# Weight chunks in HBM as two blocks of 4 KB rows, in a kernel that streams 218 MB of weights per core

### Which function is being tuned?

```python
xn = rms_norm(x, norm_mix)
qa, ka, va, oa, if_pre, qb, kb, vb, gates = split(xn @ w_in)
h_a = rms_norm(mlstm(qa, ka, va, if_pre)) * sigmoid(oa)
h_b = moba_attention(rms_norm(qb), rms_norm(kb), vb)
g = sigmoid(gates)
merged = g[..., :2048] * (h_a @ w_branch_a) + g[..., 2048:] * (h_b @ w_branch_b)
x = x + merged @ w_out
x = x + square(relu(rms_norm(x) @ w_up)) @ w_down
```

### What was edited?

The host stores each chunk as two blocks, each of 128 rows of 1024 floats (4 KB). The first block has the left half of every partition's row, the second block the right half, 512 KB further on. A load reads one 4 KB row from each block for each partition, and writes the same 8 KB of the slot as before. The last chunk's two loads read one block each. SBUF, the order of the chunks, the semaphores and all other engines are as they were.

```diff
-    w_front = nc.dram_tensor("w_front", [N_FRONT, P, CHUNK], F32, kind="ExternalInput").ap()
-    w_back = nc.dram_tensor("w_back", [N_CHUNKS - N_FRONT, P, CHUNK], F32, kind="ExternalInput").ap()
+    w_front = nc.dram_tensor("w_front", [N_FRONT, 2, P, TAIL], F32, kind="ExternalInput").ap()
+    w_back = nc.dram_tensor("w_back", [N_CHUNKS - N_FRONT, 2, P, TAIL], F32, kind="ExternalInput").ap()
...
                 if c < N_CHUNKS - 1:
-                    sp.dma_start(ring[:, c % RING, :], src).then_inc(landed[c % RING], 16)
+                    sp.dma_start(ring[:, c % RING, :].rearrange("p (two n) -> p two n", two=2),
+                                 src.rearrange("two p n -> p two n")).then_inc(landed[c % RING], 16)
                 else:
-                    sp.dma_start(ring[:, c % RING, 0:TAIL], src[:, 0:TAIL]).then_inc(landed[c % RING], 16)
-                    sp.dma_start(ring[:, c % RING, TAIL:CHUNK], src[:, TAIL:CHUNK]).then_inc(tail_landed, 16)
+                    sp.dma_start(ring[:, c % RING, 0:TAIL], src[0]).then_inc(landed[c % RING], 16)
+                    sp.dma_start(ring[:, c % RING, TAIL:CHUNK], src[1]).then_inc(tail_landed, 16)
...
+def in_halves(chunks):
+
+    return np.ascontiguousarray(chunks.reshape(-1, P, 2, TAIL).transpose(0, 2, 1, 3))
...
-    return np.concatenate(parts, axis=0)
+    return in_halves(np.concatenate(parts, axis=0))
```

### What did one profiled run look like?

The page is one execution under the profiler, slowest core; times in us unless marked ns, Lnnn a source line. Parts: engine busy times, 40 slices in busy tenths (PEclk is TensorE's granted clock), DMA queues, the critical chain, the costliest instruction groups (busy, mean ns, idle before and its releaser), DMA issues.

```text
span 673.2 us, 6901 instructions; the slowest of 8 cores (663.5 to 673.2 us)
## 1 busy us (share of the span) xinstructions
PE 506.8 (75%) x2686; PEld 243.1 (36%) x2686; DVE 93.5 (14%) x178; ACT 90.1 (13%) x193; POOL 8.9 (1%) x22
## 2 busy tenths in 40 slices
PE   6999999997979889665666666666756656666556
PEld 4756847633928466121222112112212212211112
DVE  4814314340201010000000000000000000000000
ACT  2635425350102011000000000000000000000000
POOL 0010000000000000000000000000000000000000
PEclk9999999999999999999989999999899999999999
DMA  8999999999999999999999999999999999999991
GB/s 248 337 336 341 331 339 342 342 344 336 333 344 343 342 340 329 339 340 347 344 331 345 336 346 341 339 341 334 339 349 340 343 336 336 342 336 346 335 306 53
DMA packets 31791, 221.66 MB, mean 329 GB/s; under 512 B 3472, under 2 KB 3728, under 8 KB 5264
## 3 DMA queue, kind: packets, MB, share of 16 engines
q1 hardware_dynamic: 31760, 221.23, 96.7%
HBM read 220.95 MB, written 0.26 MB: 329 GB/s over the span
## 4 chain that ended last, share of the span: by engine, by line
SPq 57%; PE 20%; DMA 20%; issue 2%; DVE 1%; ACT 1%; DVEq 0%; ACTq 0%
SPq L271 56%; DMA ring<-w_front 14%; PE ps L736 6%; DMA ring<-w_back 5%; PE ps L747 3%; PE ps L751 3%; PE ps L750 3%; PE ps L899 1%; PE ps L900 1%; PE ps L901 1%; DMA x_rows<-x_rows_in 1%; PE ps L768 1%; PE ps L812 1%; SPq L277 0%; SPq L268 0%
## 5 line engine op out<-in xcount | busy, mean ns | idle before, releaser
L736 PE MATMUL ps<-ring,x_rows 128*64 128x512 f32 x768 | 188.8, 610 | 107.4 <-DMA ring<-w_back 86.2
L736 PEld LDWEIGHTS ps<-ring,x_rows 128*64 128x64 f32 x768 | 55.8, 137 | 231.6 <-issue 231.6
L736 PE MATMUL ps<-ring,y 128*64 128x128 f32 (+2 forms) x640 | 90.2, 426 | 34.4 <-DMA ring<-w_back 34.4
L736 PE MATMUL ps<-ring,xT_own 128*64 128x512 f32 (+1 forms) x448 | 93.8, 565 | 13.7 <-DMA ring<-w_front 13.7
L736 PEld LDWEIGHTS ps<-ring,y 128*64 128x64 f32 x640 | 41.4, 136 | 82.1 <-issue 77.3
L736 PEld LDWEIGHTS ps<-ring,xT_own 128*64 128x64 f32 x448 | 31.6, 137 | 71.6 <-issue 69.1
L747 PE MATMUL ps<-w_parts,xh 128*128 128x512 f32 x96 | 39.0, 406 | 4.5 <-DVE w_parts L504 4.5
L750 PE MATMUL ps<-w_parts,xh 128*128 128x512 f32 x96 | 38.2, 398 | 0.0
L751 PE MATMUL ps<-w_parts,xl 128*128 128x512 f32 x96 | 38.1, 397 | 0.0
L504 DVE TENSOR_TENSOR w_parts<-ring,w_parts 128x512 fp32r<-128x512 f32 x48 | 31.8, 689 | 29.1 <-ACT w_parts L363 29.0
L363 ACT ACTIVATE w_parts<-ring 128x512 fp32r<-128x512 f32 x48 | 28.6, 630 | 29.3 <-PE ps L751 17.3
(11 more groups left out here) (149 smaller groups left out, 250.1 us busy)
## 6 DMA issues: line engine op xcount, KB each, us to landing
ring<-w_back SPq DMA_DIRECT2D x111, 1024.0 KB, 34.0
ring<-w_front SPq DMA_DIRECT2D x96, 1024.0 KB, 33.4
x_rows<-x_rows_in SPq DMA_DIRECT2D x4, 512.0 KB, 11.1
ring<-w_back SPq DMA_DIRECT2D x2, 512.0 KB, 29.5
x_rows<-x_own_in SPq DMA_DIRECT2D x1, 512.0 KB, 32.0
out_part<-early SPq DMA_DIRECT2D x1, 256.0 KB, 2.1
early<-pos_in SPq DMA_DIRECT2D x1, 128.0 KB, 7.6
small<-small_in SPq DMA_DIRECT2D x1, 92.5 KB, 2.5
```

The costliest lines, as they stand in the source:

```text
L736: done = pe.matmul(dst(h), feat(k, h), w[:, a:a + width], start=k == 0, stop=k == k_end - 1)
```

### How long did it take before?

| what | before |
| --- | --- |
| time, median of 3 runs | 682.79 us (680.18 to 684.48) |
| the profiled execution, span of its slowest core | 673.2 us |
| spans of the 8 cores | 663.5 to 673.2 us |
| TensorE busy (matmul) | 506.8 us, 75% |
| VectorE, ScalarE, GpSimd busy | 93.5, 90.1, 8.9 us |
| moved by DMA, mean rate | 221.66 MB, 329 GB/s |
| chain that ended last | SyncE issues of line 271 56%, DMA 20%, PE 20% |

### Did it help?

The edit cost 1.8% of the run time.

The changed kernel takes 692.87 us (692.56 to 694.44, 4 runs) against 681.48 us before (678.72 to 684.48, 4 runs) on the same chip: a ratio of 1.0181 with a 95% interval of 1.0148 to 1.0214. It is slower by 11 us (the quotient of the two medians is 1.0167, inside the interval). The time lies within the forecast range, but the forecast called no change the likeliest.

The account below looks back on a forecast made before the run. The prediction took the stream of weights to bound the kernel throughout. Its terms, 0 for bytes, 0 for issue, 0 to +3 us for packets and -1 to -3 us for the end, gave 682 us, range 670 to 697.

Parts of the forecast that it names:

- What bounds the kernel: The weight stream from first microseconds to end: queue q1 keeps the 16 DMA engines busy 96.7% of the span; TensorE waits.
- The count of packets: In the weight loads, 207 loads go from 128 packets of 8 KB to 256 of 4 KB: 26,496 more beside 31,791.
- The issues: On SyncE, issuing loads of 256 packets stays well under the 3.1 us that 1 MB lasts at 340 GB/s: 0 us.
- The packets' cost: On the DMA engines, added packets cost 0 to +3 us, since a memory-limited stream hides the engines' own cost per packet.
- The strongest counter-case: If the 4 to 16 us dip is all packet cost, 16 ns per packet adds 26 us: 708 us; over 1% slower 0.25.
- The end of the stream: Where engines end unevenly (share 0.32 from 655 to 660 us), a shallower queue may even them out: -1 to -3 us.
- The sum: Whole kernel: 0 for bytes, 0 for issue, 0 to +3 us for packets, -1 to -3 for the end, giving 682 us.

### Why was the prediction wrong?

The main cause is a price of about 9 ns of engine time for each packet that the change adds. The kernels differ in how the weights lie in HBM: before, a DMA packet carries a row of 8 KB, and after the change one of 4 KB. With both kernels on one chip, the 16 engines, busy all the time from 300 to 640 us in both, moved 341 GB/s in 8 KB packets and 333 GB/s in 4 KB packets, which is 9.2 ns for each of the 26,496 added packets, and 9.2 x 26,496 / 16 is 15.2 us of a stream that everything else waits for. By the means of the eight cores, 340.6 and 333.1 GB/s, it is 8.7 ns and 14.4 us. What an engine does in these 9 ns isn't shown.

- What bounds the kernel: right. The prediction said that only the rate of the weight stream can move the end. In the changed kernel the DMA engines' share was 1.00 from 300 to 640 us, and TensorE was busy 214 of those 340 us (on the chip where the change was timed).
- The count of packets: right. It said 26,496 more, and the page went from 31,791 to 58,287.
- The issues: right. It said that SyncE's issues of 256 packets stay far under the 3.1 us that 1 MB of weights takes. The shortest took 0.42 us.
- The packets' cost: this step failed. The prediction gave it 0 to 3 us, since "a stream that memory limits hides the engines' own cost per packet". It was 14 to 15 us. The first half of that holds: one core alone streamed 421 GB/s, eight together 341 each. The second half is false: alone, 4 KB packets ran at 409 GB/s against 421, 9.1 ns for an added packet, and beside seven other cores 9.2 ns. So the price comes on top of the time in which an engine waits for memory. The HBM Reference of the Trainium skill (Specifications (TRN2)) says that the two cores of a domain share its bandwidth and that a core alone runs well above its share. The 421 and 341 GB/s agree; with one core or all eight running, they don't tell which cores share. DMA: Bandwidth & Descriptors of the Trainium skill (Why small descriptors are slow (HBM only)) speaks of a fixed overhead per packet and finds it worthwhile to join descriptors into one packet only up to 256 B. That a packet costs something beside its bytes agrees. As a bound on what longer rows can gain, the 256 B don't hold for a kernel that is all stream: packets of 4 KB moved 2.3% less per second than those of 8 KB here, and the measurement decides.
- The strongest counter-case was the right mechanism with too large a size: 16 ns per packet, read from the slow stretch from 4 to 16 us, and 26 us in all. It took this stretch for the one in which the 1,024 packets of 2 KB of x go by. In that trace the four loads of x, issued from 1.5 to 6.2 us, landed 5.1 to 16.6 us later, so some of these packets went by after 16 us, at the full 338 GB/s. With both kernels on one chip the stretch ran at 285 to 312 GB/s over the eight cores with 8 KB weight packets and at 276 to 311 with 4 KB ones. That spread, among cores with the same packets, is about as wide as the dip from which the 16 ns were read (338 to 310), so the stretch doesn't measure the packets.
- The end of the stream: right in size, and its reason is supported. The prediction said that fewer bytes in flight even the engines out by 1 to 3 us. On the slowest cores, the time after 640 us less the work that the engines still did in it fell from 14.1 to 11.7 us, 2.4 us (the means of the eight cores give the same within 0.2 us). With 8 KB packets and a ring of 8 slots in place of 14, where a load lands after 23 us as in the changed kernel, it was 10.3 us, while the rate stayed at 340 GB/s. So the shorter way through the queue isn't the cause of the loss. That it is what helps the end rests on one profile of each kernel, on two chips, and the kernel with 8 slots wasn't faster (ratio 1.0014).
- The sum. The stream's delay can also be counted without a rate: after 640 us the engines still had 0.72 x 41.8 = 30.1 us of full work in the changed kernel and 0.53 x 30.1 = 16.0 us before, so the stream was 14.1 us behind. Less the 2.4 us at the end that is 11.7 us, by which the spans of the slowest cores differ (681.8 and 670.1 us). The times differ by 10.3 us on that chip; on the chip where the change was timed first it was 11.4 us. The 15.2 us from the two rates agree with the 14.1 within their rounding (1 ns per packet is 1.7 us).
- The new addresses have no share in it that can be seen: 4 KB packets out of the old layout, by two loads per chunk, ran at 331 to 334 GB/s, and the new layout at 333 or 334.

### What carries over to other kernels?

Where all 16 DMA engines are busy to the end, count packets as well as bytes: in this kernel each packet added by going from 8 to 4 KB cost 9 ns of engine time, whether memory was shared or not. Ask what the engines' full share is made of before calling a cost hidden; a stream can be limited by memory and still pay per packet. Read a packet's price from a long steady stretch, on one chip, and not from the start of the stream or from traces of two chips.

### What did the runs show of the hardware?

- Chips differ by as much as this change is worth. The kernel before took 681.5 us on one chip and 670.6 and 671.8 us on two others; the changed kernel moved 329 GB/s from 300 to 640 us on the first and 333 on the third.
- The price may not be the same at every size. A packet added by going from 8 to 4 KB cost 9 ns. With packets of 16 KB in place of 8 KB, one saved was worth 7 ns by the rounded rates of one core, 343 and 340 GB/s, and 5 ns by the means of the eight cores, 342.9 and 340.5. From 340.5, a price of 9 ns would have given 344.5. The time gained only 2.9 us.
- The price isn't seen in every short stretch. On the chip where both kernels were profiled, the changed one moved 337 to 344 GB/s from 16 to 40 us on the eight cores, as the kernel before did, then 313 to 324 from 40 to 50 us, and 333 or 334 in the long stretch from 300 to 640 us. Why wasn't followed up.
- The engines don't end together. In the kernel before, on the chip where both were profiled, their share fell to 0.67 from 650 to 655 us and to 0.28 in the next 5 us, while the span ran to 670.1 us (the last two numbers of a row are the share and the GB/s):

```profile
650.00:655.00 5.00, 3.56 (x16) 1.15 (x16) 0.00 (x0) 0.00 (x0) 0.00 (x0) 1.00 0.67 259
655.00:660.00 5.00, 3.98 (x18) 1.14 (x16) 0.00 (x0) 0.00 (x0) 0.00 (x0) 1.00 0.28 118
660.00:665.00 5.00, 3.92 (x20) 1.35 (x20) 0.00 (x0) 0.00 (x0) 0.00 (x0) 1.00 0.09 35
```

  From 640 us to the end the engines lack 14.1 us of work on this core (11.0 us on the mean of the eight), nearly as much as the added packets cost. That the last chunks wait for the slowest of the 16 engines is a reading of these shares; it was not tested by itself.
- Two loads per chunk out of the old layout ran at 290 to 292 GB/s from 16 to 40 us on one core of each pair of neighbours and at 317 to 326 on the other, with the engines' share near 1.00. This wasn't explained.
